# Expert loop of a hybrid decoder trunk in 512-column chunks, with a ring of seven raw slots and three high-half slots

## The diff under test

The expert stage is rewritten; everything before it stays.

- `EC` is 512, so an item has 7 chunks. The uses of weights are one list `USES` of 21 per item: gate 0, up 0, then for c = 1 to 6 gate c, up c, down c−1, and at last down 6. Each use is one 2 MB load and 24 matmuls of 512 columns.
- Raw buffers are a ring of seven 2 MB slots over all uses (`RAW`), the first five on the old ring's memory. High halves are a ring of three (`HIGH`). The low half is written over the raw slot it comes from, so a slot comes free (`w_used`) when PE has finished the use.
- PE does the 16 matmuls with the high half first and waits for the low half only ahead of the last 8.
- The next item's selection and gather come ahead of the last transposition and down use of an item, and the scatter of an item comes after the first gate use of the next. Ahead of the loop stand a selection and a gather, behind it the last scatter. The first pass scatters zeros (`ysb` and `selT` are cleared).
- ACT makes the high halves of the first three uses ahead of the router's exponential. One result bank is copied to `ysb` by ACT, the other by DVE.
- SyncE loads three slots more after the last item, and ACT and DVE make their halves; nothing uses them.

```diff
-EC = WC // 2
+EC = WC
 EN = FF // EC
 ET = EC // P
 MAXI = 12
+RAW, HIGH = 7, 3
...
+USES = [("up", 0, 0), ("up", 1, 0)]
+for _c in range(1, EN):
+    USES += [("up", 0, _c), ("up", 1, _c), ("down", 2, _c - 1)]
+USES.append(("down", 2, EN - 1))
+NU = len(USES)
+UP_G, UP_U, DOWN = [[n for n, u in enumerate(USES) if u[1] == kind] for kind in range(3)]
+assert NU % RAW == 0 and NU % HIGH == 0
+SCAT = (4, 2, 3, 7)
...
+            for n in range(NU):
+                if n < RING:
+                    last = [m for m in range(len(loads)) if m % RING == n][-1]
+                    e, cnt = A.who(loads[last][1])
+                    sp.wait_ge(a_ready[e], cnt)
+                elif n < RAW:
+                    e, cnt = A.who(("utm", 1, 1))
+                    sp.wait_ge(a_ready[e], cnt)
+                    e, cnt = A.who(("out", DEPTH - 1, KD - 1))
+                    sp.wait_ge(a_ready[e], cnt)
+                else:
+                    sp.wait_ge(w_used, n + 1)
+                moe_load(n, 0)
...
+                for n in range(NU):
+                    sp.wait_ge(w_used, i * NU + (n + 1))
+                    moe_load(n, e)
+            for n in range(HIGH):
+                sp.wait_ge(w_used, n_items * NU + (n + 1))
+                moe_load(n, 0)
...
+                def up(n):
+                    _, kind, c = USES[n]
+                    bk = ps[2 * (c % 2) + kind]
+                    pe.wait_ge(hi_ready, i * NU + (n + 1))
+                    if n == 0:
+                        pe.wait_ge(xlo_ready, i * 2 + 2)
+                    if c == 1:
+                        pe.wait_ge(scat_taken, i * 4 + 4)
+                    else:
+                        pe.wait_ge((g_silu, h_made)[kind], i * EN + max(c, 1))
...
                     for k in range(KD):
-                        pe.matmul(bk[:, 0:EC], xhi[:, k, :], wh[:, k, :], start=(k == 0), stop=False)
-                        pe.matmul(bk[:, 0:EC], xhi[:, k, :], wl[:, k, :], start=False, stop=False)
-                        last = pe.matmul(bk[:, 0:EC], xlo[:, k, :], wh[:, k, :], start=False, stop=(k == KD - 1))
-                    last.then_inc(done, 1)
+                        pe.matmul(bk[:, :], xhi[:, k, :], wh[:, k, :], start=(k == 0), stop=False)
+                        pe.matmul(bk[:, :], xlo[:, k, :], wh[:, k, :], start=False, stop=False)
+                    pe.wait_ge(lo_ready, i * NU + (n + 1))
+                    for k in range(KD):
+                        last = pe.matmul(bk[:, :], xhi[:, k, :], wl[:, k, :], start=False, stop=(k == KD - 1))
+                    last.then_inc(w_used, 1)
...
+                up(UP_G[0])
+                scatter(i)
+                up(UP_U[0])
+                for c in range(1, EN):
+                    up(UP_G[c])
+                    turn_h(c - 1)
+                    if c == 1:
+                        for b in range(2):
+                            last = pe.transpose(ps[7][:, b * P:(b + 1) * P], selg[:, b, :], ident)
+                        last.then_inc(selt_ready, 1)
+                    up(UP_U[c])
+                    down(DOWN[c - 1])
+                pe.wait_ge(sel_ready, i + 2)
+                gather()
                 turn_h(EN - 1)
-                down(EN - 1)
+                down(DOWN[EN - 1])
+            scatter(n_items)
...
+                if li == 1:
+                    emptied(act, ("out", DEPTH - 1, KD - 1))
+                    for n in range(HIGH):
+                        act.wait_ge(raw_loaded[n], 16)
+                        nc.scalar.copy(whi[n], raw_w[n]).then_inc(hi_ready, 1)
...
+                def high(m):
+                    n, later = m % NU, m // NU
+                    act.wait_ge(raw_loaded[n % RAW], i * (16 * NU // RAW) + 16 * (later * NU // RAW + n // RAW + 1))
+                    act.wait_ge(w_used, i * NU + (RAW + m - HIGH + 1))
+                    nc.scalar.copy(whi[n % HIGH], raw_w[n % RAW]).then_inc(hi_ready, 1)
...
+                for n in range(NU):
+                    how, kind, c = USES[n]
+                    if (how, kind) == ("up", 0):
+                        silu(c)
+                        if c:
+                            high_h(c - 1)
+                    if n == UP_G[1]:
+                        act.wait_ge(selt_ready, i + 1)
+                        nc.scalar.copy(selT, ps[7][:, 0:2 * P]).then_inc(selt_taken, 1)
+                    if n == NU - 2:
+                        x_high(i + 1)
+                        high_h(EN - 1)
+                    if n == NU - 1:
+                        act.wait_ge(w_used, i * NU + (RAW + NU))
+                        nc.scalar.copy(ysb[:, 0:WC], ps[5][:, :]).then_inc(y_act, 1)
+                    high(n + HIGH)
...
+                for n in range(NU):
+                    how, kind, c = USES[n]
+                    if (how, kind) == ("up", 0) and c:
+                        low_h(c - 1)
+                    if (how, kind) == ("up", 1):
+                        gate(c)
+                        if c == 0:
+                            collect(i)
+                        if c == 2:
+                            dve.wait_ge(selt_ready, i + 1)
+                            choose(i + 1)
+                    if n == NU - 2:
+                        x_low(i + 1)
+                        low_h(EN - 1)
+                    if n == NU - 1:
+                        dve.wait_ge(w_used, i * NU + (RAW + NU))
+                        V.tensor_copy(ysb[:, WC:2 * WC], ps[6][:, :]).then_inc(y_dve, 1)
+                    low(i, n + HIGH)
+            collect(n_items)
```

More of the change, by code:

```diff
@@ L742, in _, with scatter @@
                     last.then_inc(gath_ready, 1)
-                pe.wait_ge(xlo_ready, i * 2 + 2)
[L744 to L754, removed]
-                    for k in range(KD):
-                        pe.matmul(bk[:, 0:EC], xhi[:, k, :], wh[:, k, :], start=(k == 0), stop=False)
-                        pe.matmul(bk[:, 0:EC], xhi[:, k, :], wl[:, k, :], start=False, stop=False)
-                        last = pe.matmul(bk[:, 0:EC], xlo[:, k, :], wh[:, k, :], start=False, stop=(k == KD - 1))
-                    last.then_inc(done, 1)
+            def scatter(i):
+                pe.wait_ge(y_act, i + 1)
+                pe.wait_ge(y_dve, i + 1)
+                pe.wait_ge(selt_taken, i + 1)
+                pe.wait_ge(ht_low, i * EN + 1)
+                pe.wait_ge(xlo_ready, i * 2 + 2)
+                for n in range(4):
+                    c, r = n // 2, n % 2
+                    pe.matmul(ps[SCAT[n]][:, :], selT[:, c * P:(c + 1) * P], ysb[:, r * WC:(r + 1) * WC],
+                              start=True, stop=True).then_inc(scat_done, 1)
@@ L774, in down @@
                     for j in range(ET):
-                        for h_, w_, n in ((hhi, wh, 0), (hhi, wl, 1), (hlo, wh, 2)):
+                        for h_, first in ((hhi, True), (hlo, False)):
                             for r in range(2):
-                                last = pe.matmul(ps[5 + r][:, :], h_[:, c % 2, j * P:(j + 1) * P],
-                                                 w_[:, j, r * WC:(r + 1) * WC], start=(c == 0 and j == 0 and n == 0),
-                                                 stop=(c == EN - 1 and j == ET - 1 and n == 2))
@@ L780, in down @@
-                    last.then_inc(down_done, 1)
-                for c in range(EN):
-                    up(0, c)
-                    if c:
-                        turn_h(c - 1)
-                    up(1, c)
-                    if c:
-                        down(c - 1)
-                turn_h(EN - 1)
-                down(EN - 1)
-                pe.wait_ge(selt_taken, i + 1)
-                pe.wait_ge(y_taken, i + 2)
-                for n in range(4):
-                    c, r = n // 2, n % 2
-                    pe.matmul(ps[n][:, :], selT[:, c * P:(c + 1) * P], ysb[:, r * WC:(r + 1) * WC],
-                              start=True, stop=True).then_inc(scat_done, 1)
+                                pe.matmul(ps[5 + r][:, :], h_[:, j * P:(j + 1) * P], wh[:, j, r * WC:(r + 1) * WC],
+                                          start=(c == 0 and j == 0 and first), stop=False)
@@ new lines, in down @@
+                    pe.wait_ge(lo_ready, i * NU + (n + 1))
+                    for j in range(ET):
+                        for r in range(2):
+                            last = pe.matmul(ps[5 + r][:, :], hhi[:, j * P:(j + 1) * P], wl[:, j, r * WC:(r + 1) * WC],
+                                             start=False, stop=(c == EN - 1 and j == ET - 1))
+                    last.then_inc(w_used, 1)
+                up(UP_G[0])
[10 more added lines that the diff above has]
+                    down(DOWN[c - 1])
```

184 lines of the change are left out of this document (77 added, 107 removed).

## The computation

```python
def swiglu(t, w1, w3, w2):
    return (jax.nn.silu(t @ w1) * (t @ w3)) @ w2

def moe_swiglu(u, router, w1, w3, w2):
    t = u.reshape(-1, D_MODEL)
    logits = (t @ router).astype(jnp.float32)
    top_v, top_i = lax.top_k(logits, TOP_K)
    gates = jax.nn.softmax(top_v, axis=-1)
    comb = jnp.einsum("nk,nke->ne", gates,
                      jax.nn.one_hot(top_i, N_EXPERTS, dtype=jnp.float32)).astype(u.dtype)
    out = jnp.zeros_like(t)
    for e in range(N_EXPERTS):
        out = out + comb[:, e:e + 1] * swiglu(t, w1[e], w3[e], w2[e])
    return out.reshape(u.shape)
```

## The kernel as it stood

| | us |
|---|---|
| runs: median of 3 (lowest to highest) | 2456.18 (2455.56 to 2459.44) |
| the profiled execution: span from first to last instruction | 2449.7 |
| PE busy | 2181.2 (89%) |
| DVE busy | 1290.5 (53%) |
| ACT busy | 1006.9 (41%) |
| HBM read | 501.51 MB, 205 GB/s over the span |

### Its profile

One profiled execution on the slowest core, in us unless ns is written; L12 is line 12 of the kernel. 1 busy time (PEld: TensorE's weight loads), 2 busy tenths in 40 slices (PEclk: granted clock), 3 DMA queues, 4 the chain that ended last, 5 costly groups with the idle time before them and its releaser, 6 DMA issues.

```text
span 2449.7 us, 30923 instructions
## 1 busy us (share of the span) xinstructions
PE 2181.2 (89%) x12521; PEld 1846.8 (75%) x12521; DVE 1290.5 (53%) x1519; ACT 1006.9 (41%) x1080; POOL 60.6 (2%) x57
## 2 busy tenths in 40 slices
PE   6994778999989966797989989899998989989897
PEld 4883466888867853576978878797897978878786
DVE  3525221000015353305867868687786868778686
ACT  2222210000002213104656656566675656666565
POOL 1012000000000110000000000000000000000000
PEclk9996599999999985797999999999999999999999
DMA  6440002333443410013998979799797989979796
GB/s 211 166 134 34 1 35 103 138 138 125 134 172 139 133 62 0 1 64 126 345 308 286 340 249 345 248 343 337 244 352 237 348 287 306 350 253 343 252 343 215
DMA packets 362613, 504.90 MB, mean 206 GB/s; under 512 B 7284, under 2 KB 298220, under 8 KB 361972
## 3 DMA queue, kind: packets, MB, share of 16 engines
q1 hardware_dynamic: 360752, 493.58, 59.8%
q0 software_dynamic: 1264, 8.24, 0.9%
q10 hardware_dynamic: 468, 1.10, 0.1%
HBM read 501.51 MB, written 1.10 MB: 205 GB/s over the span
## 4 chain that ended last, share of the span: by engine, by line
PE 77%; DVE 10%; DMA 7%; ACT 3%; issue 2%; SPq 0%; DVEq 0%; ACTq 0%; POOL 0%; POOLq 0%
PE bank L562 10%; PE bank L777 10%; PE bank L756 9%; PE bank L678 9%; PE bank L758 8%; PE bank L757 8%; DMA kept<-in_moe_w 6%; PE bank L662 5%; DVE w_low L1388 4%; PE bank L692 4%; PE bank L630 2%; PE bank L740 2%; PE bank L537 2%; PE bank L796 1%; DVE room L1134 1%
## 5 line engine op out<-in xcount | busy, mean ns | idle before, releaser
L1388 DVE TENSOR_TENSOR w_low<-kept,w_high 128x2048 fp32r<-128x2048 f32 x378 | 849.8, 2286 | 35.0 <-ACT w_high L972 33.8
L972 ACT CAST w_high<-kept 128x2048 fp32r<-128x2048 f32 x378 | 707.3, 1908 | 137.4 <-DMA kept<-in_moe_w 136.2
L756 PE MATMUL bank<-w_high,x_high 128*128 128x256 f32 x2016 | 596.3, 296 | 33.3 <-DVE w_low L1388 29.0
L758 PE MATMUL bank<-w_high,x_low 128*128 128x256 f32 x2016 | 573.4, 284 | 0.0
L757 PE MATMUL bank<-w_low,x_high 128*128 128x256 f32 x2016 | 572.9, 284 | 0.0
L756 PEld LDWEIGHTS bank<-w_high,x_high 128*128 128x128 f32 x2016 | 388.1, 193 | 83.1 <-DVE w_low L1388 82.3
L757 PEld LDWEIGHTS bank<-w_low,x_high 128*128 128x128 f32 x2016 | 389.2, 193 | 0.0
L758 PEld LDWEIGHTS bank<-w_high,x_low 128*128 128x128 f32 x2016 | 388.5, 193 | 0.0
L562 PE MATMUL bank<-room,kept 128*128 128x272 f32 (+1 forms) x704 | 168.9, 402 | 13.2 <-DVE room L1134 13.2
L562 PEld LDWEIGHTS bank<-room,kept 128*128 128x128 f32 (+1 forms) x704 | 133.3, 191 | 46.4 <-DVE room L1134 14.1
L777 PE MATMUL bank<-w_high,h_high 128*128 128x512 f32 x504 | 157.7, 394 | 9.1 <-DVE h_low L1393 9.1
(11 more groups left out here) (241 smaller groups left out, 2287.2 us busy)
## 6 DMA issues: line engine op xcount, KB each, us to landing
kept<-in_moe_w SPq DMA_DIRECT2D x378, 1024.0 KB, 7.8
kept<-in_w_in SPq DMA_DIRECT2D x10, 2048.0 KB, 9.5
kept<-in_ffn_w SPq DMA_DIRECT2D x8, 2048.0 KB, 8.0
room<-in_w_in SPq DMA_DIRECT2D x6, 2048.0 KB, 10.9
kept<-in_w_out SPq DMA_DIRECT2D x6, 2048.0 KB, 8.0
room<-in_ffn_w SPq DMA_DIRECT2D x6, 2048.0 KB, 7.9
kept<-in_ffn_w SPq DMA_DIRECT2D x4, 1792.0 KB, 8.3
room<-in_ffn_w SPq DMA_DIRECT2D x4, 1792.0 KB, 8.4
```

The lines of the kernel that those rows point to most:

```text
L756: pe.matmul(bk[:, 0:EC], xhi[:, k, :], wh[:, k, :], start=(k == 0), stop=False)
L758: last = pe.matmul(bk[:, 0:EC], xlo[:, k, :], wh[:, k, :], start=False, stop=(k == KD - 1))
L972: nc.scalar.copy(whi[kind][:, c % 2, :], raw_w[kind][:, c % 2, :]).then_inc(hi_ready[kind], 1)
L1388: V.tensor_tensor(out=wlo[kind][:, c % 2, :], in0=raw_w[kind][:, c % 2, :], in1=whi[kind][:, c % 2, :].bitcast(F32), op=ALU.subtract).then ...
```

## A guess before measuring

PE (TensorE) was taken as the bound, with 20.1 us of boundary per item. Nine items 13.3 us shorter gain 120, less 30 for start, first item, last gather and end: 2366 us, range 2340 to 2418.

## On the chip

Change in run time: -4.2%.

The changed kernel takes 2353.35 us (median of 4 runs, 2350.5 to 2356.14) beside 2457.61 for the kernel before on the same chip: a ratio of 0.9581, 95% interval 0.9564 to 0.9598, 104 us less. The forecast was 2366 with a range of 2340 to 2418. The profiled execution has a span of 2348.8 us.

What follows compares the result with a forecast made beforehand.

Steps and rivals of the forecast that it cites:

- The sum of an item: Expert stage: matmuls, small PE work, issue time and two stalls add to 133.1 us per item against 146.4, 13.3 less.
- the issue time of 1.2 us: PE in the expert stage: a term of 1.2 us per item, 9.8 over 8, taken to stay.
- the first stall: PE waits at the second gate chunk for four scatter sums queued on DVE behind the first gate product: 3.7 us.
- dearer boundary: Rival: PE's clock falls at both stalls and DVE queues at the boundary, 4.5 us more per item, 2406; chance 0.20, shared.
- Cadence: PE's 512-column matmuls: 0.2292 us each, 5.50 per use of 24, 115.5 per item.
- The two stalls: PE idle per item: 3.7 us for the scatter sums, 1.6 us behind the gather for low h.
- What hides: ACT and DVE work beside PE fits: 12.2 and 14.6 to 15.1 us per 17.0; low halves 5 us ahead.
- The slot chain: Rival at the three high slots: late turns of 20.5 us make an item 157.6 us, 2586; slower 0.05, mild 0.02.
- Transfers: Weight loads: 44.04 MB per item ask for 331 GB/s, 370 within the loop; cost nothing.
- The boundary: Between items, 20.1 us before: 6 of the 13.3 us gained come from here, 7 from the loop.
- Start and end: Expert stage: gather begins at 1130.3, first item takes 136.1, sums end at 2349.9, and 6.5 us lie around the span.
- D: End of the last down use on PE, forecast at 2338.3 us.

Runs made afterwards that it cites:

- e2: e1 with the last transposition of h ahead of the gather and its halves ahead of those of x: 2284.01 us, ratio 0.9306.
- e3: The changed kernel with each 512-column up matmul issued as two of 256 columns: 2385.09 us, ratio 0.9713.
- e1: The changed kernel with the four scatter sums on DVE ahead of the low half of use 3, no longer behind the first gate product: 2300.49 us, ratio 0.9366.
- e10: The changed kernel with PE waiting for the low half ahead of all 24 matmuls of a use: 2353.29 us, ratio 0.9599.
- e4: The changed kernel with three raw slots instead of seven: 2773.03 us, ratio 1.1293.
- e7: The changed kernel with every load cut in two by columns, so rows are half as long: 2350.79 us, ratio 0.9583.
- e9: e8 with every load cut in two by columns (1 KB rows up, 2 KB rows down): 2283.09 us, ratio 0.9320.
- e5: The changed kernel with gather and halves of x back at an item's start, scatter and sums back at its end: 2357.18 us, ratio 0.9606.
- e6: The changed kernel with the halves of an item's first three uses made when the item begins: 2414.34 us, ratio 0.9842.
- e8: e2 with the low half of use 2 made at the head of DVE's loop instead of its end: 2282.98 us, ratio 0.9311.

## Review

### Why the prediction was right, point by point

- *The sum of an item.* Forecast 133.1, measured 132.2 in the mean of eight ((2316.48 − 1258.89) / 8, by their gathers). That it is so close is in part luck: two errors met. Without the clock the item is 130.2: a use costs 5.44, not 5.50 (8 matmuls in 1.81 us, 0.2266 each), 21 of them 1.3 less; gather and scatter 3.58 and 3.43 in the chain, 0.5 less; the issue time of 1.2 us, read off a wait row, was no cost, since e2's items have PE busy throughout. Against that the clock fell in most items after the first stall, 2.0 us in the mean. I had this as a rival (dearer boundary, 0.20) and not in the sum. It came in part: at one of the two stalls, not at both. The gain per item came out at 13.5 (145.7 less 132.2) beside the forecast 13.3, which started from 146.4, 0.7 above the mean of the kernel before.
- *Cadence.* The trace's 0.2292 was the right choice: 0.2266 was measured. The 0.2158 and 0.131 of the Trainium skill (TensorE: Matmul & The Clock Gate, section Back-to-back issue gap) were not seen in any run here. e3 puts the width at 32 us.
- *The two stalls.* 3.7 forecast, 3.15 measured; 1.6 forecast, 1.65 measured (13.2 over 8). e1 and e2 remove each by its cause.
- *What hides.* DVE 106 and ACT 86 us per item against 108 and 88; no wait on either in the loop; e10 confirms the slack of the low halves from the second item on. The slot chain binds with three raw slots (e4) and not with seven.
- *Transfers.* Cost nothing, as said, with more room than I gave them (e7, e9).
- *The boundary.* The forecast split the gain into 7 us of loop and 6 of boundary "whose gather and scatter now stand between weight uses". In the chain of the second item a round of three uses takes 16.81 us (transpositions at 1361.11 and 1377.92). Seven of them are 117.7, so the loop gained 8.6 and the boundary, from 19.4 to 14.5, 4.9. The total came out although the split was off by 1 to 1.5 us on either side, and the reason was incomplete: e5 shows that their place earned little in this version, 1.9 per item in the traces, and e6 that the boundary rests on the halves made ahead, without which an item costs 8.5 more, a part of it by the clock. Of the loop's 8.6 the width is 4.2 to 4.5 (e3); the rest no run takes apart.
- *Start and end.* The gather began at 1127.89, 2.4 before the forecast; that is no result, since in e8 and e10, which do the same up to there, it began at 1126.01 and 1130.11. D came at 2328.02 instead of 2338.3: 2.4 from the start, 7.2 from eight items 0.9 shorter, and 0.7 from the first. The sums end 10.96 after D (forecast 11.6). The median lies 4.6 above the profiled span, not 6.5. Neither is what lies around a span: every listed run of the changed kernel takes 1.7 us more than its own span, and the rest is that the profiled execution was faster than the median. Together 12.8 us: 2353.35 against 2366.

Not tried: a high ring of another depth, and the exact share of each of the parts in one sum. The single parts (width 32, halves ahead 61, places of gather and scatter 4) overlap with the clock and need not add up to 104. Between three and seven raw slots nothing was run, so the least depth that serves is open.

### What to carry to other kernels

When work is moved into the shade of other work, follow each wait of the moved piece through the in-order queue it lands in: four sums behind one product that waits for a matmul cost 53 us here, and the two changes of order in e2 gave 69 us on top of the 104. Making the operands of the next block's first uses in the last steps of this one was worth 61 us. Moving the odd small operations was worth nothing that the times can tell while they made stalls of their own (e5), and with these gone the kernel was 73 us faster than with the serial boundary (e2), so judge such a move only after its stalls are removed. A short idle of PE is priced by what follows it too, since the clock may fall behind it.

### What the runs showed of the hardware that I had not expected

- The same PE idle of 3.15 us left the clock at 2.4 GHz in one item (matmuls of 0.23 us after 1287.94) and brought it to 1.2 GHz for some 6 us in another (0.43 after 1549.95), so one kernel's items take from 130.2 to 133.1 us. Behind the 3.00 us in e5 matmuls also took 0.43 us (from 1258.20 on).
- Transfers of 1 KB and 2 KB rows move at 340 to 363 GB/s over a slice of 57 us with PE, DVE and ACT at work (e9), above the 353 that the kernel before showed over 20 us, which thus was what its loop asked for and not a limit.
- With PE busy 124.85 of 124.85 us, DVE 85% and 353 GB/s of transfers at once (e2), no engine's operations grew longer: a low half takes 4.42 us there as in e4, whose items move 248 GB/s.
